# Nine ring slots instead of six for the expert weights of a decoder block

## The diff under test

The ring has nine slots of 2 MB: five in `ring`, then three blocks of `wbuf`, then the sixth block of `ring`. The slots are used in turn by a stream of 193 pieces: 192 of the experts, and at place 72 one that holds w_ple, p and p transposed. An expert's slots therefore repeat only every third expert, and TensorE's loop runs over three experts at a time; SyncE's issues are written out. The tiles gc, sg, lin and act move to the buffer `oT`, and two scratch tiles to the last slot. w_ple_gate follows the last expert's pieces as two 2 MB transfers.

```diff
+NS = 9
+PLE_AT = PLE_AFTER * PIECES
...
-        wple_g = wbuf[:, 0:8192].rearrange("p (k n) -> p k n", k=KT)
-        wple = wbuf[:, 8192:10240].rearrange("p (k n) -> p k n", k=2)
-        v = Take(wbuf, 10240)
-        xeT = v(KT, SLOTS)
-        gc, sg, lin, act, actT, oe = v(512), v(512), v(512), v(512), v(4, P), v(512)
+        slots = [ring[:, i * 4096:(i + 1) * 4096] for i in range(5)] + [wbuf[:, i * 4096:(i + 1) * 4096] for i in range(3)] + [ring[:, 5 * 4096:6 * 4096]]
+        wple_g = [slots[i].rearrange("p (k n) -> p k n", k=4) for i in (4, 5)]
+        ple_slot = Take(slots[PLE_AT % NS])
+        wple, pin, pT = ple_slot(2, DM), ple_slot(TT, PLE), ple_slot(2, SEQ)
+        v = Take(wbuf, 12288)
+        xeT, actT, oe = v(KT, SLOTS), v(4, P), v(512)
...
+        def position(n):
+            return n if n < PLE_AT else n + 1
...
             if a is first:
                 te.wait_ge(b1_cast, 2)
-                visit(0, start=True)
-                with te.Fori(1, PLE_AFTER) as it:
-                    visit(it)
+                def three(g, late, start=False):
+                    for j in range(3):
+                        visit(g * 3 + j, lambda i: place(g, j, i, late), start=start and j == 0)
+                three(0, 0, True)
+                with te.Fori(1, PLE_AFTER // 3) as g:
+                    three(g, 0)
                 ple_pe(te)
-                with te.Fori(PLE_AFTER, NE) as it:
-                    visit(it)
+                with te.Fori(PLE_AFTER // 3, NE // 3) as g:
+                    three(g, 1)
+                for j in range(NE % 3):
+                    visit(NE - NE % 3 + j, lambda i: place(NE // 3, j, i, 1))
...
                 sp.wait_ge(o_ev, NITEM)
-                for i in range(4):
-                    load(sp, 0, i, piece)
-                sp.wait_ge(pr_used, 4)
-                load(sp, 0, 4, piece)
-                w_gate = io["w_ple_gate"][0].rearrange("(k p) n -> p k n", p=P)
-                sp.dma_start(wple_g[:, 3:KT], w_gate[:, 3:KT]).then_inc(ld_ple_gate, 16)
-                sp.wait_ge(t_ev, NT + 4)
-                load(sp, 0, 5, piece)
-                sp.wait_ge(b1_cast, 2)
-                sp.dma_start(pin, io["p"][0, 0].rearrange("(t p) d -> p t d", p=P)).then_inc(ld_p, 16)
+                for n in range(5):
+                    load_first(sp, n)
+                sp.wait_ge(pr_ps, 4)
+                load_first(sp, 5)
+                load_first(sp, 6)
                 sp.wait_ge(wo_ps, 4)
...
-                sp.dma_start(wple, io["w_ple"][0].rearrange("(k p) n -> p k n", p=P)).then_inc(ld_ple, 16)
+                load_first(sp, 7)
                 sp.wait_ge(rt_ps, 2)
                 sp.wait_ge(hp_ready, 4)
-                sp.dma_start(wple_g[:, 0:3], w_gate[:, 0:3]).then_inc(ld_ple_gate, 16)
-                with sp.Fori(1, NE) as e:
-                    for i in range(PIECES):
-                        sp.wait_ge(first["s"]["pieces_used"], e * PIECES - PIECES + (i + 1))
-                        load(sp, e, i, piece)
+                load_first(sp, 8)
+                used = first["s"]["pieces_used"]
+                for n in range(NS, NE * PIECES):
+                    if n == PLE_AT:
+                        sp.wait_ge(used, PLE_AT - NS + 1)
+                        sp.dma_start(wple, io["w_ple"][0].rearrange("(k p) n -> p k n", p=P)).then_inc(ld_ple, 16)
+                        sp.dma_start(pin, io["p"][0, 0].rearrange("(t p) d -> p t d", p=P)).then_inc(ld_p, 16)
+                    old = position(n) - NS
+                    if old == PLE_AT:
+                        sp.wait_ge(pl_ps, 4)
+                    else:
+                        sp.wait_ge(used, old + 1 if old < PLE_AT else old)
+                    load_first(sp, n)
+                w_gate = io["w_ple_gate"][0].rearrange("(k p) n -> p k n", p=P)
+                for i in range(2):
+                    sp.wait_ge(used, position(NE * PIECES) + i - NS)
+                    sp.dma_start(wple_g[i], w_gate[:, 4 * i:4 * i + 4]).then_inc(ld_ple_gate, 16)
```

## What the kernel has to compute

```python
merged = sigmoid(ga) * (o_a @ w_branch_a) + sigmoid(gb) * (o_b @ w_branch_b)
x = x + merged @ w_out
x = x + moe_ffn(rmsnorm(x, g_ffn), w_router, b_router, w_e1, b_e1, w_e2, b_e2)
x = x + sigmoid(rmsnorm(x, g_ple) @ w_ple_gate) * (p @ w_ple)

def moe_ffn(h, ...):   # top 4 of 32, softmax over the four
    gu = xe @ w1[e] + b1[e]                # w1[e] is 1024 x 2048: 8 MB
    gate = minimum(gu[:, :1024], 7.0)
    lin = clip(gu[:, 1024:], -7.0, 7.0)
    act = (lin + 1) * gate * sigmoid(1.702 * gate)
    return act @ w2[e] + b2[e]             # w2[e] is 1024 x 1024: 4 MB
```

## The kernel as it stood

| | |
|---|---|
| median of 3 runs | 1258.15 us (1257.6 to 1261.19) |
| profiled execution | 1258.03 us, span 1255.8 us |
| TensorE busy | 1149.0 us (91%) |
| VectorE, ScalarE busy | 273.6 us (22%), 188.5 us (15%) |
| bytes moved by the transfers | 448.11 MB, mean 357 GB/s |
| chain that ended last | DMA 53%, PE 44% |
| expert pieces (192 of 2048 KB) | median 24.3 us from issue to landing |

### Its profile

How to read it: one execution, slowest core, us unless ns; L and a number is a source line. 1 busy time by engine, 2 the same in 40 slices (tenths; PEclk the granted TensorE clock), 3 DMA queues, 4 the chain that set the end, 5 groups by cost and what they waited for, 6 DMA issues and landing times.

```text
span 1255.8 us, 15859 instructions
## 1 busy us (share of the span) xinstructions
PE 1149.0 (91%) x6372; PEld 476.3 (38%) x6372; DVE 273.6 (22%) x786; ACT 188.5 (15%) x405; POOL 34.8 (3%) x49
## 2 busy tenths in 40 slices
PE   7999999998999888888899988888888888888888
PEld 4455545444333333333333333333333333333334
DVE  1473534144111111111111111111111111111122
ACT  2223434222111111111110000000000000000011
POOL 2121100000000000000000000000000000000000
PEclk9999999998999999999999999999999999999999
DMA  8934150977999999999999999999999999999950
GB/s 286 313 134 162 40 135 1 377 276 295 426 430 428 427 430 428 428 428 430 428 427 430 427 427 431 427 427 431 428 427 431 427 428 430 428 428 430 428 225 34
DMA packets 51197, 448.11 MB, mean 357 GB/s; under 512 B 9265, under 2 KB 11926, under 8 KB 26502
## 3 DMA queue, kind: packets, MB, share of 16 engines
q1 hardware_dynamic: 49582, 441.45, 84.4%
q0 software_dynamic: 1264, 5.27, 1.3%
q10 hardware_dynamic: 328, 1.08, 0.4%
HBM read 446.71 MB, written 4.22 MB: 359 GB/s over the span
## 4 chain that ended last, share of the span: by engine, by line
DMA 53%; PE 44%; ACT 1%; DVE 1%; issue 1%; SPq 0%; ACTq 0%; POOL 0%; DVEq 0%; POOLq 0%
DMA ring<-in_w_e 52%; PE ps L349 14%; PE ps L1279 7%; PE ps L1361 5%; PE ps L375 3%; PE ps L1478 2%; PE ps L1392 2%; PE ps L1413 2%; PE ps L1325 2%; PE ps L328 1%; PE ps L1352 1%; PE ps L319 1%; PE ps L1333 1%; PE ps L410 1%; PE ps L1295 0%
## 5 line engine op out<-in xcount | busy, mean ns | idle before, releaser
L349 PE MATMUL ps<-ring,wbuf 128*64 128x512 f32 x2048 | 461.3, 596 | 60.1 <-DMA ring<-in_w_e 59.6
L349 PEld LDWEIGHTS ps<-ring,wbuf 128*64 128x64 f32 x2048 | 140.2, 136 | 362.9 <-issue 231.9
L375 PE MATMUL ps<-ring,wbuf 128*64 128x512 f32 x1024 | 226.8, 595 | 21.6 <-ACT wbuf L433 21.6
L478 DVE TENSOR_SCALAR wbuf<-ps 128x512 f32<-128x512 f32 x32 | 22.1, 692 | 746.2 <-PE ps L349 746.2
L375 PEld LDWEIGHTS ps<-ring,wbuf 128*64 128x64 f32 x1024 | 70.7, 137 | 155.6 <-issue 127.9
L429 ACT ACTIVATE wbuf<-wbuf 128x512 f32<-128x512 f32 x32 | 20.1, 629 | 519.8 <-DVE wbuf L478 519.8
L1279 PE MATMUL ps<-wbuf,hT 128*128 128x512 f32 (+2 forms) x224 | 87.0, 548 | 1.0 <-ACT hT L669 1.0
L328 PE MATMUL ps<-wbuf 64*128 64x512 f32 x264 | 65.6, 615 | 0.7 <-ACT wbuf L435 0.7
L1361 PE MATMUL ps<-wbuf,hT 128*128 128x512 f32 x128 | 61.8, 612 | 0.0
L1279 PEld LDWEIGHTS ps<-wbuf,hT 128*128 128x128 f32 x224 | 43.2, 195 | 41.7 <-issue 38.8
L319 PE MATMUL ps<-misc,gat 128*128 128x64 bf16 x1584 | 53.7, 193 | 1.6 <-DVE gat L1117 1.6
(11 more groups left out here) (231 smaller groups left out, 676.3 us busy)
## 6 DMA issues: line engine op xcount, KB each, us to landing
ring<-in_w_e SPq DMA_DIRECT2D x192, 2048.0 KB, 24.3
wbuf<-in_w_in SPq DMA_DIRECT2D x9, 2048.0 KB, 8.8
wbuf<-in_w_out SPq DMA_DIRECT2D x1, 4096.0 KB, 14.2
rel_rows_repeated<-rel_rows POOLq DMA_DIRECT2D x1, 3072.0 KB, 19.8
wbuf<-in_w_ple_gate SPq DMA_DIRECT2D x1, 2560.0 KB, 17.3
ring<-rel_rows_repeated POOLq DMA_DIRECT2D x1, 2048.0 KB, 11.0
wbuf<-in_w_branch_a SPq DMA_DIRECT2D x2, 1024.0 KB, 9.9
wbuf<-in_w_branch_b SPq DMA_DIRECT2D x1, 2048.0 KB, 16.3
```

The source lines that it names most:

```text
L349: l = mm((G, Lb)[n // 2][(n % 2) * SLOTS:(n % 2 + 1) * SLOTS, :], xeT[:, k, :], ring3[:, i, r * 2 * DFF + n * 512:r * 2 * DFF + (n + 1) * ...
L375: l = mm(O[n * SLOTS:(n + 1) * SLOTS, :], actT[:, r, h * SLOTS:(h + 1) * SLOTS], ring3[:, i, r * DM + n * 512:r * DM + (n + 1) * 512], sta ...
L478: d.tensor_scalar(gc, ps[0][:, :], LIMIT, None, ALU.min).then_inc(s["gc_ready"], 1)
```

## Forecast, written ahead of the run

The prediction took the weight stream to bound the expert loop. Its sum was 1258.15 - 11.6 = 1246.6 us; it forecast 1246.8 us, 8 times in 10 between 1244 and 1251 us.

## On the chip

Change in run time: -0.28%.

| | before | after |
|---|---|---|
| median of 20 runs each | 1259.33 us (1255.62 to 1262.53) | 1255.68 us (1253.04 to 1259.22) |
| ratio, 95% interval | | 0.9972 (0.9962 to 0.9982) |
| span of the profiled execution | 1255.8 us | 1251.6 us |
| share of the chain that ended last: DMA, PE | 53%, 44% | 38%, 58% |
| median time from issue to landing of an expert piece | 24.3 us | 38.0 us |

The kernel is 0.28% faster, where 0.9% had been forecast. The steady part is as it was the earlier trace rows: in the windows of the changed kernel the transfers move 428 GB/s between 400 and 700 us.

A forecast was written before the change was run, and what follows sets the result against it.

The forecast's parts named there:

- The weight stream is the limit in the expert loop: Expert loop: an expert's six pieces cost 29.4 us of transfers at 428 GB/s; TensorE needs 26.2 us without waiting.
- About the same bytes have landed when the first slot is given back: Before the first expert's slot returns at 297.12 us: 18.1 MB loaded by the old kernel, 18.9 MB by the new.
- The last w1 piece has 11.6 us less of stream ahead of it: Stream's end: three pieces fewer (14.7 us), w_ple and p more (3.1 us); landing near 1190.3 us instead of 1201.9.
- The gate weights, now last, are hidden: After the last expert: gate weights land about 1210 us, first use about 1212 us, some 2 us to spare.
- The slower side: Expert loop: deeper ring with unrolled issue leaves the stream dry, 2 us in each of ten rounds, 20 us; chance 0.03.

## Afterwards

### Why the prediction was wrong

The prediction was 1246.8 us (its sum, 11.6 us saved, gives 1246.6); the kernel took 1255.68 us, 3.65 us less than before. Main cause: the new kernel asks for three 2 MB weight pieces, the fifth to the seventh, ahead of the load of the expert biases b_e1. That load then takes 13.7 us instead of 7.1, VectorE holds the first residual sum behind it, TensorE idles 5.0 us and then runs some products at a lower clock, and the first expert starts 7.4 us late, counted from the branch products ahead of it. With the three pieces asked for only when b_e1 had landed, and all else of the change kept, the kernel took 1246.13 us beside 1258.83 (ratio 0.9904): the first expert was on time again, and what the change gains behind it, 9.6 us, stayed. That this time is so near to the forecast is in part chance, as the stages of the two profiles give only 9.4 of the 12.7 us. With six slots, a fifth piece asked for early and 2.5 MB of w_ple_gate ahead of b_e1, the kernel took 1264.78 us beside 1259.24: the harm does not need the nine slots.

Point by point:

- The weight stream is the limit in the expert loop, and more slots do not speed it up. Right: 428 GB/s between 400 and 700 us in both kernels.
- About the same bytes have landed when the first slot is given back, and that happens when it did before, at 297 us. **This is the step that failed**: it took the work ahead of the first expert as untouched by the earlier issues. The bytes were right: from the start until the first slot came back the transfers moved 57.6 MB, 56.9 before, and the prediction had 0.8 more. The time was wrong: the first slot came back at about 302.3 us, although the profiled execution was 2.1 us ahead at the last branch products. The loss is not made up later. TensorE has time to spare per expert, but the stream sets the end, and its pause in front of the first expert, which was there before as well, ended at 287.8 us instead of 282.5. With nine slots the time from the first expert's start to the end was 952.8 to 953.4 us in four kernels, however late the first expert came.
- The last w1 piece has 11.6 us less of stream ahead of it. The mechanism is right and the size a little off: from the first expert's start to the end the kernel gained 9.5 us. Of the 2.1 us missing, about 1.5 belong to w_ple and p in the stream. They were taken at 428 GB/s, 3.1 us for 1.31 MB. In the chain of waits of the changed kernel, two experts with them between take 668.35 - 604.96 = 63.4 us and the next two 727.17 - 668.35 = 58.8, so they cost 4.6 us. Why 1.5 us more than their bytes ask for stays open: the stream did not slow down, as it moved 27.0 MB at 427 GB/s in those 63.4 us, where twelve pieces with w_ple and p are 26.5 MB. The other 0.5 us are in the tail (54.4 us from the last w1 piece to the end, 53.9 before).

```profile
604.96 3.65 PE ps L369 x16
...
668.35 3.65 PE ps L369 x16
...
727.17 3.65 PE ps L369 x16
```

- The gate weights, now last, are hidden. Right: they landed at about 1217.0 us, and their first product started at 1219.45, 22.3 us after the last w1 piece, 21.9 before.
- The slower side was named as a stream that runs dry inside the loop, at 2 us for each round of three experts. No run shows such a loss: the share was 1.01 between 400 and 700 us. The stall came ahead of the loop.

How b_e1 came to be late: while its three loads of 256 KB share the transfer engines with weight pieces, it gets little of them, although it is on another issuer's queue (13.7 us for 0.79 MB). The Trainium skill, on the page "DMA: Bandwidth & Descriptors", section "Queues, rings and completion order", says that every engine takes turns between the queues that have work for it, packet by packet, and that SyncE's and ScalarE's queues share the same 16 engines. The traces agree that the two share the engines: between 250 and 265 us of the changed kernel the queue of b_e1 had 19.4% of the engines' time, for 0.79 MB, and the queue of the weight pieces 81.9%, for 4.15 MB; that the turns go by packets no run here shows. The load took 4.8 us from its last issue with the three pieces held back, 11.2 with the sixth and seventh alone held back, and 13.7 with none held back.

The fall of the clock: after the idle time the granted clock was 0.59 of full speed between 270 and 275 us, so it spent most of that stretch at the lower of its two levels, 1.2 GHz, and six products took 4.56 us, 2.58 in the kernel before. With b_e1 ahead of the three pieces the granted clock stayed at 1.00 there. The Trainium skill, on the page "TensorE: Matmul & The Clock Gate", section "What's actually happening", says that the clock gate halves the array's clock when the engine has been idle; the trace agrees.

### What to carry to other kernels

A prefetch that uses idle transfer engines is not free while a small load that someone waits for is still to come: look for every load that is issued in the stretch into which the prefetch moves, on every queue, and for what stands behind it on the engine that waits. Ask for the small load first and let the prefetch wait for it to land, or move its consumer behind the work of the critical path; here the first gave back all of the 7.4 us, the second 5.4. When a change moves two stages in opposite ways, cut both traces at the same instructions and compare stage by stage: the total, 0.28%, hid a gain of 9.5 us and a loss of 7.4.

### What the runs showed of the hardware

While b_e1 was in flight the transfers moved fewer bytes although they count as busy: in the changed kernel 275 GB/s at a share of 1.00 between 255 and 260 us, against 426 at the same share between 245 and 250 us, and 451 right after it had landed (264 to 266 us). The kernel before shows it as well (259 GB/s at 0.91 between 255 and 260 us). Why these loads (32 rows of 8 KB each, the same rows three times) fill the engines with so little was not tried. w_ple and p in the middle of the stream do not show it: the transfers moved 427 GB/s at a share of 1.01 while these two were carried, between 605 and 668 us.
